# Next-layer modulation moved into the gate/up chunks in half-width pieces, with a weight ring of five and two weight sums on GpSimd

**Profile.** How to read it: one execution, slowest core, us unless ns; L and a number is a source line. 1 busy time by engine, 2 the same in 40 slices (tenths; PEclk the granted TensorE clock), 3 DMA queues, 4 the chain that set the end, 5 groups by cost and what they waited for, 6 DMA issues and landing times.

```text
span 3411.0 us, 49405 instructions
## 1 busy us (share of the span) xinstructions
PE 3207.2 (94%) x20482; PEld 2902.6 (85%) x20482; DVE 1959.9 (57%) x3055; ACT 1185.4 (35%) x1940; POOL 491.7 (14%) x374
## 2 busy tenths in 40 slices
PE   5999999999699999987989999999997999999999
PEld 4998766669599999987979987666696999999999
DVE  5894745547865555489645947455416555554432
ACT  3222445552432232232132224455525322223321
POOL 0010322222011111101000103222220111111000
PEclk7997999999799999999999979899998999999999
DMA  6310000015222222377531100000210222223642
GB/s 262 97 36 1 12 5 5 3 74 189 85 72 77 78 78 78 122 245 258 161 118 47 36 1 13 4 5 3 81 72 33 90 61 76 78 78 127 191 143 98
DMA packets 98670, 280.76 MB, mean 82 GB/s; under 512 B 9424, under 2 KB 12944, under 8 KB 93968
## 3 DMA queue, kind: packets, MB, share of 16 engines
q1 hardware_dynamic: 91536, 252.44, 22.2%
q0 software_dynamic: 6912, 25.17, 2.6%
HBM read 227.60 MB, written 49.98 MB: 81 GB/s over the span
## 4 chain that ended last, share of the span: by engine, by line
PE 77%; DVE 13%; ACT 4%; DMA 4%; issue 2%; POOL 0%; SPq 0%; DVEq 0%; ACTq 0%
PE ps L1391 28%; PE ps L913 11%; PE ps L1422 10%; PE ps L1304 7%; DVE dots L2670 3%; DVE dots_o L2489 2%; PE ps L1269 2%; PE ps L1138 2%; PE ps L1291 2%; PE ps L1290 2%; PE ps L1292 2%; DMA wada_f<-wada_c 2%; PE ps L1080 1%; PE ps L1040 1%; DVE pmx L2379 1%
## 5 line engine op out<-in xcount | busy, mean ns | idle before, releaser
L1391 PE MATMUL ps<-t_low,wr 128*128 128x288 f32 x4224 | 582.4, 300 | 20.7 <-ACT diag L1860 10.8
L1391 PEld LDWEIGHTS ps<-t_low,wr 128*128 128x128 f32 x4224 | 576.6, 192 | 22.0 <-issue 16.6
L1391 PE MATMUL ps<-t_up,wr 128*128 128x288 f32 x3168 | 440.1, 300 | 19.1 <-DVE t_up L2517 10.8
L1391 PEld LDWEIGHTS ps<-t_up,wr 128*128 128x128 f32 x3168 | 432.5, 192 | 24.0 <-issue 14.7
L913 PE MATMUL ps<-a_hi,w_halves 128*128 128x384 f32 x1992 | 411.9, 338 | 13.9 <-DVE a_lo L2034 6.2
L1422 PE MATMUL ps<-gs_low,wr 128*128 128x288 f32 x2688 | 367.6, 298 | 22.3 <-DVE z L2659 10.2
L1422 PEld LDWEIGHTS ps<-gs_low,wr 128*128 128x128 f32 x2688 | 360.9, 190 | 28.2 <-DVE wr L2637 13.9
L913 PEld LDWEIGHTS ps<-a_hi,w_halves 128*128 128x128 f32 x1992 | 349.2, 188 | 24.7 <-DVE a_lo L2034 8.1
L2379 DVE TENSOR_REDUCE pmx<-ps 128x1 f32<-128x384 f32 (+1 forms) x400 | 213.7, 542 | 175.3 <-PE ps L1269 171.4
L1304 PE MATMUL ps<-pt,va 128*128 128x512 f32 (+1 forms) x608 | 302.2, 579 | 0.0
L2465 DVE TENSOR_TENSOR wr<-z,wr 128x512 fp32r<-128x512 f32 x228 | 181.9, 799 | 187.9 <-ACT wr L1809 187.9
(11 more groups left out here) (308 smaller groups left out, 4518.2 us busy)
## 6 DMA issues: line engine op xcount, KB each, us to landing
f_raw<-wdn SPq DMA_DIRECT2D x176, 256.0 KB, 3.7
acts<-z SPq DMA_DIRECT2D x44, 576.0 KB, 7.1
f_raw<-wgu SPq DMA_DIRECT2D x24, 1024.0 KB, 6.0
wada_f<-wada_c POOLq DMA_DIRECT2D x48, 512.0 KB, 3.9
z<-wgu SPq DMA_DIRECT2D x20, 1024.0 KB, 6.4
w_raw<-win SPq DMA_DIRECT2D x32, 512.0 KB, 3.8
gs_low<-acts SPq DMA_DIRECT2D x56, 288.0 KB, 3.4
wada_o<-wada_b SPq DMA_DIRECT2D x24, 512.0 KB, 4.3
```

The costliest lines, as they stand in the source:

```text
L1391: mm = MM(ps[:, bank + j, 0:QC], wr[:, SLOT[i], w, ks], t[:, a, k, j * QC:(j + 1) * QC], start=(first and k == 0 and n == 0), stop=(k == K ...
```

**Timings so far.**

| | before |
|---|---|
| time, median of 3 runs (lowest to highest) | 3413.62 us (3413.15 to 3416.41) |
| profiled execution: its own time, span | 3412.83 us, 3411.0 us |
| TensorE matmuls busy | 3207.2 us (94%) |
| VectorE busy | 1959.9 us (57%) |
| ScalarE busy | 1185.4 us (35%) |
| GpSimd busy | 491.7 us (14%) |
| chain that ended last, by engine | PE 77%, DVE 13%, ACT 4%, DMA 4%, issue 2% |
| of it, modulation in the down stage | DVE dots L2670 3%, DMA wada_f 2% |

**Task.**

```python
sh1, sc1, g1, sh2, sc2, g2 = jnp.split(jax.nn.silu(cond) @ p['w_ada'] + p['b_ada'], 6, axis=-1)
h = rmsnorm(x, p['norm1_g']) * (1 + sc1) + sh1
...
h2 = rmsnorm(x, p['norm2_g']) * (1 + sc2) + sh2
gu = h2 @ p['ffn_w_gu']
x = x + g2 * ((jax.nn.silu(gu[..., :D_FF]) * gu[..., D_FF:]) @ p['ffn_w_down'])
```

**Patch.** The second layer's modulation leaves the down stage. It is now done in the first layer's gate/up chunks 2 to 21 on VectorE, in 96 items instead of 48: an item is one vector over half of the 1,024 features (512 elements, two instructions, one per request); the second half adds to the first half's result. A chunk has five places for one item each (`extra`). The loads of 256 KB per item go through SP's queue, behind the loads of gate/up weights and the stores of activations that it already carries. To make room in memory, `wr` has five slots instead of seven, so a weight can be split only when the product five before it is done; the orders of ScalarE's and VectorE's work in a chunk are rewritten for that, and the first two low halves of the down stage move into the last chunk. Two of each chunk's four weight sums go from VectorE to GpSimd (`later_sums`). The ring and the sums act in both layers, the items in the first only.

```diff
+        RING = 5
+        def w_slot(f, i):
+            return order_of(0).index(i) if f == 0 else (nth(f, i) - 8) % RING
+        def d_slot(st):
+            return (7 * (FC - 1) + st) % RING
+        def slot_free(n):
+            return n + (1 if n < RING else 8 - RING)
...
+        ITEMS = 2 * 48
+        def items_at(f, place):
+            if 2 <= f <= 11:
+                n = 5 * (f - 2) + place
+                return (n,) if n < ITEMS // 2 else ()
+            n = ITEMS // 2 + 5 * (f - 12) + place - 1
+            return (n,) if f >= 12 and ITEMS // 2 <= n < ITEMS else ()
...
+                def load_half(n):
+                    h, m = n // 48, n % 48
+                    if n % 48 == 0:
+                        if h:
+                            sp.wait_ge(adao_used.sem, LATE + n)
+                        else:
+                            sp.wait_ge(f_pr.sem, f_pr.at(l, 7))
+                        sp.dma_start(crow_f[:, :, :], crow_d[:, :, h * KH * P:(h + 1) * KH * P]).then_inc(crow_o_in.sem, 16)
+                    elif n >= 2:
+                        sp.wait_ge(adao_used.sem, LATE + n - 1)
+                    sp.dma_start(wada_f[:, n % 2], wada_c[:, m, h * KH * P:(h + 1) * KH * P]).then_inc(next_in[n % 2].sem, 16)
                 for f in range(FC):
                     if f >= 1 and f + 2 < FC:
                         sp.wait_ge(f_wlo.sem, f_wlo.at(l, low_nth(f, 4)))
                         load_raw(f + 2)
-                    if f:
-                        store(f - 1)
+                    for place in range(5):
+                        if l + 1 < DEPTH:
+                            for n in items_at(f, place):
+                                if n + 2 < ITEMS:
+                                    load_half(n + 2)
+                        if f and place == 0:
+                            store(f - 1)
+                    if f == 1 and l + 1 < DEPTH:
+                        load_half(0)
+                        load_half(1)
...
-                    A(wr[:, SLOT[i], 0, :], src, ACT.Copy).then_inc(f_whi.sem, 1)
+                        act.wait_ge(f_pr.sem, f_pr.at(l, slot_free(nth(f, i) - 8)))
+                    A(wr[:, w_slot(f, i), 0, :], src, ACT.Copy).then_inc(f_whi.sem, 1)
...
                 for f in range(1, FC):
                     following = f + 1 < FC
-                    weight_high(f, 4)
+                    weight_high(f, 7)
                     silu2(f - 1)
                     copy_a(f)
+                    weight_high(f, 3)
+                    weight_high(f, 4)
+                    copy_d(f)
                     if following:
                         weight_high(f + 1, 1)
+                    silu1(f)
+                    if following:
                         weight_high(f + 1, 6)
-                    copy_d(f)
+                    if l + 1 < DEPTH and f in (1, 11):
+                        act.wait_ge(crow_o_in.sem, 32 if f == 1 else 48)
+                        A(crow_f[:, :, :], crow_f[:, :, :], ACT.Silu).then_inc(crow_o_ok.sem, 1)
                     if following:
                         weight_high(f + 1, 5)
-                    silu1(f)
-                    if following:
-                        for i in (2, 7, 3):
-                            weight_high(f + 1, i)
+                        weight_high(f + 1, 2)
...
+                def next_modulation(n):
+                    h, m = n // 48, n % 48
+                    if n == 0:
+                        dve.wait_ge(vec_in.sem, vec_in.at(l + 1, 16))
+                    if m == 0:
+                        dve.wait_ge(crow_o_ok.sem, 2 + h)
+                    dve.wait_ge(next_in[n % 2].sem, 16 * (n // 2 + 1))
+                    for s in range(2):
+                        if s:
+                            own.settle()
+                        else:
+                            dve.wait_ge(adao_used.sem, LATE + n)
+                        at0 = mods[:, l + 1, m, s:s + 1] if h else vecs[:, V_BADA + m:V_BADA + m + 1]
+                        ins = V.tensor_tensor_reduce(z[:, :, KH * P:HALF], wada_f[:, n % 2, :].rearrange("p (c n) -> p c n", c=KC),
+                                                     crow_f[:, s, :].rearrange("p (c n) -> p c n", c=KC), 1.0, at0,
+                                                     ALU.mult, ALU.add, mods[:, l + 1, m, s:s + 1])
+                        if s:
+                            ins.then_inc(adao_used.sem, 1)
+                        else:
+                            own.inc(ins)
+                def extra(f, place):
+                    if l + 1 < DEPTH:
+                        for n in items_at(f, place):
+                            next_modulation(n)
...
+                def down_lows(st):
+                    d_low(st)
+                    if st < FC:
+                        g_low(st)
+                    elif FC + 2 <= st < 2 * FC + 2:
+                        g_low(st - 2)
                 for f in range(1, FC):
                     following = f + 1 < FC
                     up1(f - 1)
+                    weight_low(f, 7)
+                    extra(f, 0)
+                    weight_low(f, 3)
+                    middle(f)
                     weight_low(f, 4)
+                    extra(f, 1)
                     if following:
                         weight_low(f + 1, 1)
                         weight_sums(f + 1, 0)
-                    middle(f)
+                    extra(f, 2)
                     if following:
                         weight_low(f + 1, 6)
-                        weight_low(f + 1, 5)
-                        weight_low(f + 1, 2)
-                        weight_sums(f + 1, 1)
+                    else:
+                        down_lows(0)
                     upper(f)
                     if following:
-                        weight_low(f + 1, 7)
+                        weight_low(f + 1, 5)
+                    else:
+                        down_lows(1)
+                    extra(f, 3)
                     gate2(f)
                     if following:
-                        weight_low(f + 1, 3)
-                def d_low(st):
-                    dve.wait_ge(f_whi.sem, f_whi.at(l, d_nth(st) - 28))
-                    TT(wr[:, st % 4, 1, :], d_raw(st), wr[:, st % 4, 0, :].bitcast(F32), ALU.subtract).then_inc(f_wlo.sem, 1)
-                def g_low(n):
-                    t = g_slot(n)
-                    dve.wait_ge(f_whi.sem, f_whi.at(l, g_nth(n) - 28))
-                    TT(t[:, 1, :], t[:, 1, :].bitcast(F32), t[:, 0, :].bitcast(F32), ALU.subtract).then_inc(f_wlo.sem, 1)
+                        weight_low(f + 1, 2)
+                    extra(f, 4)
...
-                def next_modulation(m):
-                    if m == 0:
-                        dve.wait_ge(vec_in.sem, vec_in.at(l + 1, 16))
-                        dve.wait_ge(crow_o_ok.sem, 2)
-                    dve.wait_ge(next_in[m % 2].sem, 16 * (m // 2 + 1))
-                    for s in range(2):
-                        own.settle()
-                        own.inc(V.tensor_tensor_reduce(dots[:, :], wada_f[:, m % 2, :], crow_f[:, s, :], 1.0, vecs[:, V_BADA + m:V_BADA + m + 1],
-                                                       ALU.mult, ALU.add, mods[:, l + 1, m, s:s + 1]))
-                    own.settle()
-                    dve.sem_inc(adao_used.sem, 1)
                 for st in range(STEPS_D):
-                    d_low(st)
-                    if st < FC:
-                        g_low(st)
-                    elif FC + 2 <= st < 2 * FC + 2:
-                        g_low(st - 2)
+                    if st >= 2:
+                        down_lows(st)
                     if st == 2:
                         up1(FC - 1)
-                    if l + 1 < DEPTH and 12 <= st < 60:
-                        next_modulation(st - 12)
+                    if l + 1 < DEPTH and st == 8:
+                        dve.wait_ge(adao_used.sem, LATE + ITEMS)
+                        norm_gain(0, V_N1, l + 1)
+                        norm_gain(1, V_N2, l + 1)
                     if st >= FC and st % FC == 1:
                         fold(st // FC - 1)
-                if l + 1 < DEPTH:
-                    norm_gain(0, V_N1, l + 1)
-                    norm_gain(1, V_N2, l + 1)
                 fold(3)
...
+                def later_sums(f):
+                    x11, x12, x21 = raw_piece(f, 0, 0), raw_piece(f, 0, 1), raw_piece(f, 1, 0)
+                    pool.wait_ge(f_s.sem, f_s.at(l, 2 * f + 1))
+                    pool.wait_ge(f_wlo.sem, f_wlo.at(l, low_nth(f - 1, 3)))
+                    G.tensor_tensor(sums_of(f, 2), x11, x21, ALU.subtract)
+                    G.tensor_tensor(sums_of(f, 3), x12, sums_of(f, 1), ALU.subtract).then_inc(f_s.sem, 1)
                 for f in range(FC):
+                    if 1 <= f and f + 1 < FC:
+                        later_sums(f + 1)
                     up2(f)
-                if l + 1 < DEPTH:
```

(94 more changed lines are left out.)

**Outcome.** The edit saved 1.5% of the run time.

The changed kernel takes 3362.85 us (median of 4 runs, 3361.96 to 3365.12) against 3414.74 us for the kernel before on the same chip. The ratio is 0.9849, with a 95% interval of 0.9832 to 0.9866: about 52 us faster. The profiled execution has a span of 3361.4 us, 49.6 us less than before.

What follows compares the result with a forecast made beforehand. VectorE was taken to bound the first layer's down stage, TensorE the gate/up chunks receiving the work. 3413.6 us less 46 of give-back plus 8 of stall gave about 3376 us, range 3364 to 3400 us.

Steps and rivals of the forecast that it cites:

- the stall of 0.4 us per chunk: First layer's gate/up chunks with moved items: TensorE would stall about 0.4 us per chunk in 20 chunks, 8 us in all.
- late weights and GpSimd's interference: Gate/up chunks: third item's weights maybe 2 us late; a GpSimd multiply of 1.44 us stretched a VectorE subtraction to 1.91 us.
- VectorE's load: First layer's gate/up chunks: from 12.4 us, plus about 8 us of items, less two 0.68 us sums, about 19 of 22.4 us.
- the two evictions with little slack: Gate/up chunks: product 4 and the next product 6 each wait for an eviction, with only some 2.4 us to spare.
- The give-back in the down stage: First layer's down stage: moving the modulation away returns nearly all of the 47.6 us gap to the second layer, say 46 us.
- GpSimd's two sums: Gate/up chunks: two sums of 0.68 us leave VectorE, while GpSimd gets two more operations per chunk that can slow VectorE.
- The ring of five, in the second layer: Second layer, ring alone: should cost nothing, since each weight is still ready some 10 us early.

**Why the prediction was right in its direction and wrong in its size.**

The main cause: in the first layer's down stage TensorE no longer waits for the second layer's modulation. That stage fell from 331.1 to 281.4 us: 38.1 us of idle time of TensorE and 11.6 us in which the same matmuls took longer. These 49.7 us are the whole gain of the profiled execution (49.6 us). In the gate/up chunks, where the work now stands, it made TensorE wait 0.42 us in all. The forecast was 3376 us, with 3364 to 3400 us as its range; the kernel took 3362.85 us.

**The step that failed: the stall of 0.4 us per chunk, 8 us in all; it measured 0.42 us.** I reckoned that VectorE would have about 19 of a chunk's 22.4 us to do, and that late weights and GpSimd's interference would push evictions past the products that wait for them. VectorE's load came out near the forecast, 396.16 us of 489, or 18.1 us a chunk, but partly by luck: the dots with their result reads took 188.7 us, about 9.5 us a chunk where I had 8 (a half-length dot takes 0.75 us, not half of 1.28), while the subtractions for the low weight halves fell from 126.0 to 104.1 us. Both disturbances came too: the third item's weights were some 2 us late (33.0 us of such waits in all), and a dot of 0.75 us stretched to 1.92 us beside a GpSimd operation. But the two evictions with little slack, some 2.4 us by the forecast, still ended 0.94 and about 0.7 us before their products in the chunk looked at. A chunk's lateness does not add to the next one's: VectorE has made it up by the time it waits for the next chunk's first weights (it was idle for 1.52 us there). TensorE waited for one of these evictions once in all these chunks, for 0.42 us, and that came from something I had not named: the load of the second half of the condition rows, for which ScalarE stood 7.63 us. The first layer's gate/up matmuls took 519.2 us, against 518.4 us before. With the moved dots cut to an eighth of their length the kernel took 3364.0 us, and with two more sums per chunk on VectorE 3359.89 us: neither taking work from VectorE there nor giving it more moved the time. The term should have been close to zero. A lateness is paid only when it exceeds the slack in front of the product that waits, and I added two latenesses into an average charge without laying them beside that slack.

**The give-back in the down stage: right in its cause, incomplete in its mechanism, and 49.7 us instead of 46.** The mechanism was that two dots of 1.28 us per step asked more of VectorE than a step's 3.2 us of TensorE, and the steps did follow each other every 4.04 us. As the attainable time I took the second layer's stage, 283.5 us, less a little for imperfection; the changed stage ran without any wait, in 281.4 us. The dots were also not all of it. In the kernel before, the stage took 323.6 us with the modulation's loads cut, 300.3 us with its dots cut, and 289.0 us with both cut (3369.31 us for the kernel). So the dots' time was worth 30.8 us as long as the loads stayed, the loads 7.5 us as long as the dots stayed, and both 42.1 us. With the dots short, VectorE, which does its work in the order of the program, waited 52.8 us for the 512 KB loads and was late with a fold that TensorE waited 6.90 us for. Another 7.6 us came with the change, 6.4 of them in the stage's first eight steps, ahead of any dot: about 4.6 us go with the 1 MB load of condition rows and the first modulation weights, which had made the first down weights late (TensorE waited 3.14 and 0.95 us there), and most of the other 1.8 us is a wait for an eviction that the new order does not have. The last 1.2 us stay open. The forecast's number, the gap between the two layers, held all of this, but its reason held only the dots' time.

**GpSimd's two sums: their net effect on the time is nothing.** I had counted 1.4 us a chunk off VectorE's load for them, and interference against them. With both back on VectorE the kernel took 3359.89 us, the same: VectorE's waits for weights shrank by 22.7 us as it took 28.8 us of sums back. What the two effects are worth one by one was not measured.

**The ring of five, in the second layer: right.** I had expected it to cost nothing by itself. There it acts without items, and gate/up took 518.6 us against 519.5 before, the down stage 283.2 against 283.5.

**The range.** Its lower end stood at 3364 us, that is, at a stall of zero and 4 us more than the forecast give-back. Both came about, and the kernel ended 1 us below, less than the spread of its own runs (3361.96 to 3365.12 us). The stall (0.42 for 8 us) and the give-back (49.7 for 46 us) make up 11.3 of the 13.2 us between forecast and time; the rest is within the spread of the kernel before.

**What to carry to other kernels.**

Before moving work to an engine with room, list the operations there that another engine waits for, and lay the expected lateness beside the slack in front of each: here 81% load on VectorE, with items some 2 us late, cost 0.42 us in 20 chunks because the two tight evictions kept 0.7 and 0.9 us in an ordinary chunk. When a stage is slow for a moved piece of work, the piece's loads and the waits behind them go with it, so what cutting its arithmetic alone gives (30.8 of 49.7 us here) understates what the move gives back. Help from a second engine for the receiving one is worth testing alone: two sums on GpSimd bought nothing, because VectorE had waits of about that length to put them in.

**What the runs showed of the hardware that was not expected.**

Half the length is not half the time: a dot over 1,024 elements took 1.28 us, over 512 elements 0.75 us, over 64 elements 0.285 us (in the down stage with the dots cut). Worked out from the first and the last, that is about 1.04 ns per element and 0.22 us that do not depend on length; the 512 elements fit it.

A VectorE dot with both inputs in SBUF took 1.92 us when it began 0.44 us into a GpSimd addition of 1.81 us on `z`: it ended 0.55 us after the addition did, about the time of 512 elements at 1.04 ns. The dot at 1147.24 ended 0.56 us after the GpSimd operation that it had met. The Trainium skill, "SBUF — State Buffer", section "Who interferes with whom", says that a VectorE instruction with two SBUF inputs contends with a GpSimd instruction that reads SBUF, that the ports the two share are an exclusive lock, and that the order of issue decides who waits; the trace agrees, with 0.75 us alone and 1.92 us beside the addition. What I had not expected is how little of it adds up: 52.05 us less GpSimd work (122.78 to 70.73 us in the chunks) shortened the mean dot only from 912 to 855 ns. Nor does it go with the instruction that is cut: with the dots an eighth as long, the subtractions of 716 ns took 911 ns.
